# Working the seams between stages by tiles of 128 tokens in a two-block transformer kernel

### Which function is being tuned?

```python
def post_norm_update(x, y, mod, j, g, b):
    gate = mod[:, 3 * j + 2][:, None, :]
    return layer_norm_2(ALPHA * x + gate * y, g, b)
def swiglu(h, wi, wo):
    a, g = jnp.split(h @ wi, 2, axis=-1)
    return (a * jax.nn.silu(g)) @ wo
def half_ffn_sublayer(x, mod, j, wi, wo, g, b):
    y = 0.5 * swiglu(modulate(x, mod, j), wi, wo)
    return post_norm_update(x, y, mod, j, g, b)
# D_MODEL = 1024, D_FF = 2816, SEQ = 256; modulate(x, mod, j) is x * (1 + scale) + shift
```

### Which lines change?

At the four seams of the second block inside layer 0's second half and layer 1, and at the end, work goes by token tile. The last two chunks of a feed-forward are reordered so that the last products of tile 0 come before those of tile 1; the hidden tile of the last chunk is transposed tile by tile. mix0 and mix1 take all columns of tile 0 and then of tile 1, with all four weight pieces held in the split slots throughout. `Norm.finish` does the whole normalization of one tile, in DVE's order right behind that tile's statistics, and it now shares both tiles' x between ACT and DVE (before, ACT did all of tile 0 by itself). The transposed operand of the next stage (`LhsByTiles`) is made for tile 0 first and lies in another place, `xu`, where the stage before still reads `xt`. The next stage begins with the first half of tile 0's first up product (or two units of Fourier's), then come tile 1's transposes, then the rest. The splits of weight pieces are put at other places in the programs of ACT and DVE around a seam. The last store is one of each tile instead of one of both. `Norm` and `ResidualRows` are also used by the first block, and its last expert group now takes its outputs by tile first. The scratch of one modulation stage moves to `xt_plain`, which lies where `xt` is.

```diff
+class LhsByTiles(Lhs):
+
+
+
+    def plan(self, s):
+        self.use = []
+        for t in range(NT):
+            self.use.append([self.k.bank() for _ in range(2)])
+            self.k.drop(self.use[t])
+            yield
+
+    def tile(self, t, q):
+        return [(self.name, "hi", t, q), (self.name, "lo", t, q)]
+
+    def half(self, j):
+        return [n for t in range(NT) for n in self.tile(t, j // 2)]
+
+    def whole(self):
+        return self.half(0) + self.half(KD // 2 - 1)
+
+    def parts(self, t, q):
+        return [w[:, q * KH:(q + 1) * KH, t * P:t * P + P] for w in self.dst]
+
+    def scaled(self, q):
+        return self.m["ex"][:, q, :].rearrange("p (k n) -> p k n", k=KH)
+
+    def pe(self, s):
+        for t in range(NT):
+            for q, use in enumerate(self.use[t]):
+                s.wait_ge(("ld", "ident"), self.ready[t], self.k.empty(use))
+                for i in range(KH):
+                    kk = q * KH + i
+                    last = s.e.transpose(self.k.ps(use[0])[:, i * P:i * P + P], self.src[:, t, kk * P:kk * P + P],
+                                         self.m["ident"][:])
+                s.then_inc(last, "pe_turn", (self.name, "turned", t, q))
+            if t == NT - 1:
+                s.mark((self.name, "turned"))
+            yield
+
+    def act(self, s):
+        scale, shift = self.affine
+        for t in range(NT):
+            for q, use in enumerate(self.use[t]):
+                if t == 0 or q == 1:
+                    s.wait_ge((self.name, "turned", t, q), *self.affine_ready, *self.scratch_free)
+                    if t:
+                        s.wait_ge((self.name, "lo", 0, q))
+                    for i in range(KH):
+                        kk, c = q * KH + i, slice(i * P, i * P + P)
+                        s.then_inc(s.e.activation(self.m["ex"][:, q, c], self.k.ps(use[0])[:, c], ACT.Identity,
+                                                  bias=shift[:, kk:kk + 1], scale=scale[:, kk:kk + 1]), "act_out",
+                                   ("bank", *use), (self.name, "scaled", t, q))
+                if t == 0:
+                    self.upper(s, t, q)
+            if t:
+                for q in range(2):
+                    self.upper(s, t, q)
+            yield
+
+    def upper(self, s, t, q):
+        s.wait_ge((self.name, "scaled", t, q), self.free)
+        s.then_inc(s.e.activation(self.parts(t, q)[0], self.scaled(q), ACT.Copy), "act_out", (self.name, "hi", t, q))
+
+    def dve(self, s):
+        scale, shift = self.affine
+        for t in range(NT):
+            if t:
+                use = self.use[t][0]
+                s.wait_ge((self.name, "turned", t, 0), *self.affine_ready, (self.name, "lo", 0, 0))
+                for i in range(KH):
+                    c = slice(i * P, i * P + P)
+                    s.then_inc(s.e.tensor_scalar(self.m["ex"][:, 0, c], self.k.ps(use[0])[:, c], scale[:, i:i + 1],
+                                                 shift[:, i:i + 1], ALU.mult, ALU.add), "dve_out",
+                               ("bank", *use), (self.name, "scaled", t, 0))
+            for q in range(2):
+                h, l = self.parts(t, q)
+                s.wait_ge((self.name, "hi", t, q), self.free)
+                s.then_inc(s.e.tensor_tensor(l, self.scaled(q), h.bitcast(F32), ALU.subtract), "dve_out",
+                           (self.name, "lo", t, q))
+            yield
+
+    def pool(self, s):
+        return iter((None, None))
...
+    def finish(self, s, t):
+
+        rstd, nb = self.m["rstd"][:, t:t + 1], self.m["nb"][:, t:t + 1]
         s.wait_prev()
         s.then_inc(s.e.bn_aggr(self.m["mv"][:, t, :], self.m["bn"][:, t, :, :]), "dve_out")
         s.wait_prev()
-        s.then_inc(s.e.tensor_scalar(self.m["rstd"][:, t:t + 1], self.m["mv"][:, t, 1:2], EPS, None, ALU.add),
-                   "dve_out", (self.name, "var", t))
-
-    def shift(self, s, t):
-        rstd, nb = self.m["rstd"][:, t:t + 1], self.m["nb"][:, t:t + 1]
+        s.then_inc(s.e.tensor_scalar(rstd, self.m["mv"][:, t, 1:2], EPS, None, ALU.add), "dve_out", (self.name, "var", t))
         s.wait_ge((self.name, "root", t))
         s.then_inc(s.e.reciprocal(rstd, rstd), "dve_out")
         s.wait_prev()
         s.then_inc(s.e.scalar_tensor_tensor(out=nb, in0=self.m["mv"][:, t, 0:1], scalar=-1.0, in1=rstd, op0=ALU.mult,
                                             op1=ALU.mult), "dve_out", (self.name, "shift", t))
-
-    def last(self, s):
-        t = NT - 1
-        self.shift(s, t)
         s.wait_prev()
         part = self.x[:, t, 0:BANK]
-        s.then_inc(s.e.tensor_scalar(part, part, self.m["rstd"][:, t:t + 1], self.m["nb"][:, t:t + 1], ALU.mult,
-                                     ALU.add), "dve_out", (self.name, "centred", t))
-
-    def act(self, s):
-        for t in range(NT):
-            rstd, first = self.m["rstd"][:, t:t + 1], BANK if t == NT - 1 else 0
-            s.wait_ge((self.name, "var", t))
-            s.then_inc(s.e.activation(rstd, rstd, ACT.Sqrt), "act_out", (self.name, "root", t))
-            s.wait_ge((self.name, "shift", t))
-            part = self.x[:, t, first:]
-            s.then_inc(s.e.activation(part, part, ACT.Identity, bias=self.m["nb"][:, t:t + 1], scale=rstd), "act_out",
-                       (self.name, "acted", t))
+        s.then_inc(s.e.tensor_scalar(part, part, rstd, nb, ALU.mult, ALU.add), "dve_out", (self.name, "centred", t))
+
+    def act(self, s, t):
+        rstd, part = self.m["rstd"][:, t:t + 1], self.x[:, t, BANK:]
+        s.wait_ge((self.name, "var", t))
+        s.then_inc(s.e.activation(rstd, rstd, ACT.Sqrt), "act_out", (self.name, "root", t))
+        s.wait_ge((self.name, "shift", t))
+        s.then_inc(s.e.activation(part, part, ACT.Identity, bias=self.m["nb"][:, t:t + 1], scale=rstd), "act_out",
+                   (self.name, "acted", t))
...
+    def plan(self, s):
+        self.n = [[self.k.piece(part) for part in pair] for pair in self.weights]
+        self.use = [[self.k.bank() for _ in range(NT)] for _ in self.weights]
+        yield "tile"
+        for uses in self.use:
+            self.k.drop(uses)
+
+    def pool(self, s):
+        yield "tile"
+
+    def pe(self, s):
+        hi, lo = self.lhs.dst
+        for t in range(NT):
+            tok = slice(t * P, t * P + P)
+            for c in range(len(self.weights)):
+                ps = self.k.ps(self.use[c][t][0])
+                s.wait_ge(self.k.empty(self.use[c][t]))
+                for part, n in enumerate(self.n[c]):
+                    wh, wl = self.k.halves(n, KH)
+                    s.wait_ge(self.lhs.half(2 * part), self.lhs.half(2 * part + 1), ("hi", n), ("lo", n))
+                    for j in range(KH):
+                        kk = part * KH + j
+                        for i, (a, b) in enumerate(((hi, wh), (hi, wl), (lo, wh))):
+                            last = s.e.matmul(ps[:], a[:, kk, tok], b[:, j, :], start=(kk == 0 and i == 0),
+                                              stop=(kk == KD - 1 and i == 2))
+                    s.then_inc(last, "pe_gemm", self.done(c, t), ("used", n))
+                if t and c == 0:
+                    yield "tile"
+        s.mark((self.name, "pe"))
+
     def act(self, s):
-        yield from super().act(s)
-        self.residual.norm.act(s)
+        self.k.split_hi(s, self.n[0][0] + SPLIT_SLOTS)
+        self.residual.norm.act(s, 0)
+        yield "tile"
+        self.k.split_hi(s, self.n[0][1] + SPLIT_SLOTS + 1)
+        self.residual.norm.act(s, 1)
         s.mark((self.name, "act"))
 
     def dve(self, s):
-        self.evac = (None, lambda s, c, t, ps, done, bank: self.residual.dve(s, t, c, ps, done, bank))
-        yield from super().dve(s)
-        self.residual.norm.last(s)
+        self.k.split_lo(s, self.n[0][0] + SPLIT_SLOTS)
+        for c in range(2):
+            self.half_tile(s, 0, c)
+        self.residual.norm.finish(s, 0)
+        self.half_tile(s, 1, 0)
+        yield "tile"
+        self.k.split_lo(s, self.n[0][0] + SPLIT_SLOTS + 1)
+        self.half_tile(s, 1, 1)
+        self.k.split_lo(s, self.n[0][1] + SPLIT_SLOTS + 1)
+        self.residual.norm.finish(s, 1)
         s.mark((self.name, "dve"))
+
+    def half_tile(self, s, t, c):
+        self.residual.dve(s, t, c, self.k.ps(self.use[c][t][0]), self.done(c, t), ("bank", *self.use[c][t]))
...
+        for i in range(self.n - 2 if self.ends else self.n):
...
+        if self.ends:
+            i = self.n - 2
+            yield "up", i + 1, 0
+            yield "tick", i, 0
+            yield "turn", i, 0
+            yield "up", i + 1, 1
+            yield "tick", i, 1
+            yield "turn tile", i + 1, 0
+            yield "down tile", i, 0
+            yield "turn tile", i + 1, 1
+            yield "tick", i, 2
+            yield "down tile", i + 1, 0
+            yield "down tile", i, 1
+            yield "down tile", i + 1, 1
...
+    def first_up(self, s, order):
+
```

(148 more changed lines are left out.)

93 lines of the change are left out of this document (51 added, 42 removed).

### What does the profiler show before the change?

The page is one execution under the profiler, slowest core; times in us unless marked ns, Lnnn a source line. Parts: engine busy times, 40 slices in busy tenths (PEclk is TensorE's granted clock), DMA queues, the critical chain, the costliest instruction groups (busy, mean ns, idle before and its releaser), DMA issues.

```text
span 2193.0 us, 24742 instructions
## 1 busy us (share of the span) xinstructions
PE 2015.1 (92%) x9742; PEld 1672.9 (76%) x9742; DVE 1555.6 (71%) x1938; ACT 997.4 (45%) x1164; POOL 198.8 (9%) x264
## 2 busy tenths in 40 slices
PE   6999889999998999989979998688999899988996
PEld 5989669787877877768868886567888688777885
DVE  4577674678666787759767777877877787766444
ACT  4444454454444676533343434564333443344442
POOL 1000000000000000001011110260111121000000
PEclk9999889999999999989989999799999899989998
DMA  7566435546654998867648874105987598535550
GB/s 281 191 209 227 135 109 189 186 144 226 214 162 161 332 346 310 282 209 264 198 162 280 278 245 146 42 20 189 317 291 248 197 319 291 192 100 170 192 184 27
DMA packets 252051, 453.03 MB, mean 207 GB/s; under 512 B 11872, under 2 KB 141152, under 8 KB 251936
## 3 DMA queue, kind: packets, MB, share of 16 engines
q1 hardware_dynamic: 224848, 359.17, 48.4%
q0 software_dynamic: 26400, 90.12, 12.4%
q10 hardware_dynamic: 688, 2.16, 0.3%
HBM read 450.35 MB, written 1.05 MB: 206 GB/s over the span
## 4 chain that ended last, share of the span: by engine, by line
PE 80%; DVE 12%; ACT 5%; issue 2%; POOL 1%; DMA 0%; ACTq 0%; DVEq 0%
PE bank L2129 30%; PE bank L2156 14%; PE bank L478 13%; PE bank L537 5%; PE bank L1760 5%; PE bank L1783 3%; DVE lo L269 3%; ACT hi L260 2%; PE bank L2011 1%; PE bank L2140 1%; POOL work L932 1%; PE bank L345 1%; DVE bn L1175 1%; PE bank L1658 1%; DVE work L1269 1%
## 5 line engine op out<-in xcount | busy, mean ns | idle before, releaser
L269 DVE TENSOR_TENSOR lo<-raw,hi 128x2048 fp32r<-128x2048 f32 x330 | 751.8, 2286 | 322.0 <-ACT hi L260 320.1
L260 ACT ACTIVATE hi<-raw 128x2048 fp32r<-128x2048 f32 x330 | 627.9, 1910 | 324.0 <-PE bank L2156 167.5
L2129 PE MATMUL bank<-hi,xt_hi 128*128 128x512 f32 x1008 | 404.3, 401 | 9.6 <-DVE xt_lo L404 9.6
L2129 PE MATMUL bank<-hi,xt_lo 128*128 128x512 f32 x1008 | 396.9, 394 | 0.0
L2129 PE MATMUL bank<-lo,xt_hi 128*128 128x512 f32 x1008 | 396.6, 393 | 0.0
L2129 PEld LDWEIGHTS bank<-hi,xt_hi 128*128 128x128 f32 x1008 | 192.0, 190 | 49.8 <-issue 11.4
L2129 PEld LDWEIGHTS bank<-hi,xt_lo 128*128 128x128 f32 x1008 | 191.7, 190 | 41.7
L2129 PEld LDWEIGHTS bank<-lo,xt_hi 128*128 128x128 f32 x1008 | 192.3, 191 | 38.9 <-issue 0.2
L2156 PE MATMUL bank<-hi,ht_hi 128*128 128x512 f32 x504 | 165.4, 402 | 6.0 <-DVE ht_lo L2215 6.0
L2156 PE MATMUL bank<-hi,ht_lo 128*128 128x512 f32 x504 | 161.3, 394 | 0.0
L2156 PE MATMUL bank<-lo,ht_hi 128*128 128x512 f32 x504 | 160.8, 393 | 0.0
(11 more groups left out here) (388 smaller groups left out, 3293.5 us busy)
## 6 DMA issues: line engine op xcount, KB each, us to landing
raw<-in_ffn_wi SPq DMA_DIRECT2D x220, 512.0 KB, 5.0
raw<-in_w SPq DMA_DIRECT2D x68, 1024.0 KB, 6.5
raw<-in_ffn_wo SPq DMA_DIRECT2D x55, 1024.0 KB, 5.0
raw<-in_w_in SPq DMA_DIRECT2D x40, 1024.0 KB, 5.1
spare<-in_mod_w POOLq DMA_DIRECT2D x76, 512.0 KB, 5.9
b<-in_mod_w POOLq DMA_DIRECT2D x68, 512.0 KB, 5.2
raw<-in_w SPq DMA_DIRECT2D x32, 512.0 KB, 5.0
raw<-in_w_branch SPq DMA_DIRECT2D x12, 1024.0 KB, 5.0
```

Source lines behind the costliest of these rows:

```text
L260: s.then_inc(s.e.activation(self.m["hi"][:, n % SPLIT_SLOTS, 0:used], self.raw(n)[:, 0:used], ACT.Copy), "act_hi", ("hi", n))
L269: s.then_inc(s.e.tensor_tensor(self.m["lo"][:, n % SPLIT_SLOTS, 0:used], self.raw(n)[:, 0:used], self.m["hi"][:, n % SPLIT_SLOTS, 0:used]. ...
L2129: last = s.e.matmul(ps[:], a[:, kk, tok], b[:, j, :], start=(kk == 0 and p == 0), stop=(kk == KD - 1 and p == 2))
```

### What were the times without the change?

| | |
|---|---|
| median of 3 runs | 2193.94 us (2193.38 to 2194.93) |
| profiled execution's own time, its span | 2194.81 us, 2193.0 us |
| mean granted TensorE clock | 0.952 |
| busy: PE, DVE, ACT, POOL | 92%, 71%, 45%, 9% |
| chain that ended last | PE 80%, DVE 12%, ACT 5%, issue 2%, POOL 1% |
| hi of one weight piece (ACT, L260) | 1910 ns, x330 |
| lo of one weight piece (DVE, L269) | 2286 ns, x330 |
| PE busy and granted clock, 1476 to 1510 us (mix0 to the second feed-forward of layer 0) | 26.57 of 34 us, 0.90 |
| the same, 1688 to 1720 us (between two feed-forwards) | 23.29 of 32 us, 0.82 |
| the same, 1900 to 1946 us (feed-forward to Fourier) | 32.12 of 46 us, 0.85 |
| the same, 1955 to 1990 us (mix1 to the last feed-forward) | 27.57 of 35 us, 0.88 |
| the same, 2160 to 2193 us (the end) | 15.87 of 33 us, 0.79 |

### Did it help?

The edit cost 0.93% of the run time.

The kernel with the change took 2215.51 us (median of 4 runs, 2212.76 to 2217.28) against 2194.43 us before: ratio 1.0093, 95% interval 1.0075 to 1.011. It is 21 us slower; 2172 us was forecast.

The account below looks back on a forecast made before the run. TensorE bounds the second block inside stages but stands still at seams. Savings of 16 us at seams, about 5 at the end and some 4 of clock, against about 4 lost: together about 21 us, giving 2172 us, range 2156 to 2187.

Parts of the forecast that it names:

- gains and splits crowd behind the first products and may starve the second up piece: Behind the next stage's first products: a loss of about 4 us counted against the change.
- strongest way to the other side: All four split slots held through a mix: next chunks wait for pieces, 6 us or more every seam, 2200 us; slower 0.06.
- The other stages stay within 1 us: Stages other than the seams and the end: their times change by no more than 1 us.
- 8 us left at the feed-forward seam out of 12.6: Seam between two feed-forwards: a cost of 8 us remains from 12.6, saving 4.6.
- 8 at Fourier's out of 16.3: Seam into the Fourier stage: a cost of 8 us remains from 16.3, saving 8.3.
- it saved 16 us: All four seams: savings of 4.6 between feed-forwards, 8.3 at Fourier and 3 at the mixes, 16 us.
- tile 1's chain: What stays at a seam: about 2 us last half, 3 normalization, 2 transposes, plus vector-engine work queued ahead.
- as forecast (about 5): The end: about 5 us gained by no wait for the last split, earlier statistics and half a store.
- 4 us of clock: Shorter stops should return some 4 us of TensorE clock, granted at 0.82 in the feed-forward seam.
- The mixes were put at 3 us: Seams behind mix0 and mix1: 9 to 10 us remain at each from 11.1, saving 3 us.

### Why was the prediction wrong?

The forecast was 2172 us, 22 below the kernel before, and the change made it 21 us slower. It summed, seam by seam, what tile 0's chain (normalization, transposes, scaling, split) would no longer cost. The seams lie behind the product mix0, between two feed-forwards, ahead of the Fourier mix and behind the product mix1.

**The main cause is a bank that came round too early.** The transposes of tile 1 draw two banks from a ring of four while the next feed-forward's first chunk holds the other two. Chunk 1's first up product therefore goes to chunk 0's banks, and these are free only when VectorE has read them, behind four operations that finish the normalization and three weight splits (6.7 us together). TensorE stood for 6.6 us at each of three seams, and the clock was 0.50 behind each stop. With other banks for chunk 1, and nothing else changed, the kernel took 2198.6 us instead of 2215.5. With the banks left and only one split ahead of that read it took 2200.1. The forecast had a term of 4 us for "gains and splits crowd behind the first products and may starve the second up piece". It named the queue and the place, saw the second piece as what would be missing, and never followed which banks the new transposes draw; the term was 15 to 17 us. The "strongest way to the other side" named 6 us at every seam, which is the size that came at three of them. It put that down to weight pieces that come late; with other banks, TensorE did wait for the piece itself there, but only 1.85 to 1.90 us. The Trainium skill, Perfetto Trace Analysis, section Matmuls, says that independent groups of matmuls should rotate through different PSUM banks so that evacuation overlaps the next group; the two runs agree (6.6 us with the same banks, 1.85 with others).

**"The other stages stay within 1 us" was wrong.** The class behind the mixes also makes the first block's output product, whose next stage isn't tiled. By token tiles it needs all four weight pieces within its first half, and nothing uses the early tile. The stretch up to the next transposes grew from 68.1 to 73.5 us: TensorE stopped 1.7 us inside the product for its last piece, and 8.2 us instead of 5.3 ahead of the transposes. That second part came with weight splits in other places of VectorE's order, which the same class sets. With that product alone by column half again, and its splits in their old places, the kernel took 2206.8 us, 8.7 less, and the stretch was 68.9 us.

**The gain at the seams was over-sized by the folds.** The forecast had 8 us left at the feed-forward seam out of 12.6, and 8 at Fourier's out of 16.3: with the mixes it saved 16 us. With the banks repaired TensorE's stops at the four seams still summed to 37.9 us, against 37.4 before the change, so as written the tiling saved nothing at the seams; only the end gained. Three VectorE operations of 0.16 us, which fold scale and shift for the next operand, were left behind both tiles' residual halves. Tile 0 was transposed and couldn't be scaled: ScalarE waited 4.3 us for them between the feed-forwards. The forecast took "tile 1's chain" as all that stays and didn't ask what tile 0's first scaling needs. With other banks, the first block's output product by column half and one earlier weight split, the kernel took 2190.3 us, and with these three operations moved ahead of the residual halves as well 2175.2 us. TensorE stopped 3.00 us instead of 5.64 there, and kept its clock up to the next stop. The Trainium skill, PSUM — Partial Sum Buffer, section Engine vs sequencer instructions, says that the queues of VectorE and ScalarE are strictly first in, first out; the trace agrees, with 0.5 us of folds released only behind 4 us of residual work.

**Two weight splits stood ahead of tile 1 in the Fourier stage.** TensorE stopped 6.1 us in its first phase (5.0 in the kernel of 2190.3 us). With the splits behind that phase the stop was 0.7 us and 2 us came back before the second phase. The kernel took 2185.1 us instead of 2190.3, with overlapping intervals; the traces place 2.6 us in the stage.

**What was right.** The end gained 4.8 us (28.8 to 24.0 us from the last up product), as forecast (about 5). The mechanism itself works: with the three obstacles removed (banks, output product, folds) the kernel is 20 us faster than before (ratio 0.9916, 0.9894 to 0.9937). That this is close to the 22 us forecast is in part luck. The stops at the four seams fell by 12 us (37.4 to 25.5) where 16 had been counted, and from mix0 on TensorE's busy time fell by 2.7 us where 4 us of clock had been counted; in return the 4 us counted against the change were mostly repaired away. The mixes were put at 3 us; their stops fell by 5.5 (7.4 each to 4.3 and 5.0). That kernel also has the earlier weight split. By itself it only moved a stop to tile 1's transposes and gave nothing measurable.

The parts add up only roughly. Banks (17 us) and the first block's output product (9) exceed the 21 us of the slowdown by 5, about the gain at the end. Of these 9 us the traces place about 5.

### What carries over to other kernels?

When a seam is split by tiles, write down for the new order every engine's queue and every bank drawn from a ring: an extra draw between two users shifts who reuses whose bank, and a bank is only free when its reader's queue gets there. Before counting a tile's early arrival as a gain, ask what its first consumer needs; here three operations of 0.16 us queued behind the other tile cost 15 us in all. Where the next stage doesn't take the early tile, tile order only asks for the weights sooner.

### What did the runs show of the hardware?

Behind most stops TensorE's granted clock was down, but the length of the stop doesn't decide by itself.

- After the stop of 5.64 us between the feed-forwards it was 0.50 (1.2 GHz) in the stretch 1724.4 to 1727.4 us, and after the 6.59 us at mix0 0.50 too (1531.9 to 1535.0).
- The stops of 4.78 us at mix0 and 4.75 us at mix1 were both followed by 0.50 (1509.5 to 1512.5, 2000.0 to 2003.0). The first product behind the one at mix0 was still recorded at 0.51 us, the next at 0.63.
- Stops of one length went both ways. With the three small fold operations moved ahead, behind 3.00 us the clock was 1.00 (2.4 GHz) between the feed-forwards (1698.3 to 1700.8) and 0.56 at Fourier (1902.0 to 1905.4). With other banks for chunk 1, three stops of 1.85, 1.90 and 1.85 us stand at the same place of three feed-forwards: behind them it was 1.00 (1527.0 to 1530.4), 0.61 (1734.0 to 1737.4) and 0.55 (2007.5 to 2011.0).

The repair of a stop was worth more than the stop. Moving the three fold operations took 9.8 us of stops away and made the part from mix0 on 15.3 us shorter; the other 5.5 us are the same products at a higher clock.
